# Forgetting attention in a two-block forward pass: the sums of squares of queries and keys, taken over partitions on TensorE or over columns on VectorE

**Trace summary.** How to read it: one execution, slowest core, us unless ns; L and a number is a source line. 1 busy time by engine, 2 the same in 40 slices (tenths; PEclk the granted TensorE clock), 3 DMA queues, 4 the chain that set the end, 5 groups by cost and what they waited for, 6 DMA issues and landing times.

```text
span 2949.8 us, 35645 instructions
## 1 busy us (share of the span) xinstructions
PE 2841.3 (96%) x14310; PEld 2302.4 (78%) x14310; DVE 1502.1 (51%) x1928; ACT 802.3 (27%) x1164; POOL 1069.0 (36%) x486
## 2 busy tenths in 40 slices
PE   7999999989999999999999999999997999999997
PEld 5887787767788888888878888888785777777776
DVE  7334614124665665556755566666537343344445
ACT  4221203222100000000244444333423333333332
POOL 4233584214343444434422222222236333333235
PEclk9999999999999999999999999999998999999998
DMA  3011221001111111111222222222122111111114
GB/s 142 29 36 72 92 101 50 29 22 43 43 43 50 50 43 50 43 50 46 98 65 75 68 65 62 62 65 61 53 100 79 37 36 36 36 41 42 40 36 153
DMA packets 99158, 173.09 MB, mean 59 GB/s; under 512 B 30640, under 2 KB 60240, under 8 KB 98896
## 3 DMA queue, kind: packets, MB, share of 16 engines
q1 hardware_dynamic: 91312, 144.92, 15.0%
q10 hardware_dynamic: 7200, 24.19, 2.2%
q0 software_dynamic: 512, 2.07, 0.2%
HBM read 152.21 MB, written 18.94 MB: 58 GB/s over the span
## 4 chain that ended last, share of the span: by engine, by line
PE 86%; DVE 6%; POOL 3%; ACT 2%; issue 2%; DMA 1%; ACTq 0%; DVEq 0%; POOLq 0%; SPq 0%
PE gemm L639 19%; PE gemm L640 18%; PE gemm L641 18%; PE small L639 3%; PE small L640 3%; PE small L641 3%; PE small L784 3%; PE small L1321 2%; PE small L1343 2%; PE small L1331 1%; PE small L810 1%; POOL w_lo L546 1%; PE small L926 1%; PE gemm L756 1%; PE small L1184 1%
## 5 line engine op out<-in xcount | busy, mean ns | idle before, releaser
L639 PE MATMUL gemm<-h_hi,w_hi 128*128 128x512 f32 x2560 | 1080.5, 422 | 51.3 <-DVE h_lo L2127 12.0
L640 PE MATMUL gemm<-h_lo,w_hi 128*128 128x512 f32 x2560 | 1017.0, 397 | 0.0
L641 PE MATMUL gemm<-h_hi,w_lo 128*128 128x512 f32 x2560 | 1016.3, 397 | 0.0
L544 POOL TENSOR_TENSOR w_hi<-w_raw,unit_col 128x1024 fp32r<-128x1024 f32 x180 | 351.6, 1953 | 1493.0 <-PE gemm L641 1263.8
L639 PEld LDWEIGHTS gemm<-h_hi,w_hi 128*128 128x128 f32 x2560 | 486.0, 190 | 162.8 <-issue 31.0
L641 PEld LDWEIGHTS gemm<-h_hi,w_lo 128*128 128x128 f32 x2560 | 483.8, 189 | 117.9
L640 PEld LDWEIGHTS gemm<-h_lo,w_hi 128*128 128x128 f32 x2560 | 486.4, 190 | 99.0 <-issue 6.0
L546 POOL TENSOR_TENSOR w_lo<-w_raw,w_hi 128x1024 fp32r<-128x1024 f32 x180 | 483.3, 2685 | 14.1
L605 POOL TENSOR_TENSOR w_hi<-w_raw,unit_col 128x1024 fp32r<-128x1024 f32 x32 | 60.6, 1894 | 339.9 <-PE gemm L641 339.8
L2353 DVE TENSOR_TENSOR norm<-gemm,norm 128x1024 f32<-128x1024 f32 x44 | 53.9, 1225 | 192.4 <-PE gemm L641 188.6
L640 PE MATMUL small<-act_lo,w_hi 128*128 128x512 f32 x352 | 139.1, 395 | 0.0
(11 more groups left out here) (427 smaller groups left out, 3901.4 us busy)
## 6 DMA issues: line engine op xcount, KB each, us to landing
w_raw<-w_stream SPq DMA_DIRECT2D x201, 512.0 KB, 3.2
x_spill<-xres ACTq DMA_DIRECT2D x16, 512.0 KB, 2.6
xres<-x_t SPq DMA_DIRECT2D x8, 512.0 KB, 8.6
xres<-x_t ACTq DMA_DIRECT2D x8, 512.0 KB, 5.9
xres<-g_rows SPq DMA_DIRECT2D x8, 512.0 KB, 3.7
norm<-g_rows SPq DMA_DIRECT2D x8, 512.0 KB, 3.8
mt_plane<-xres SPq DMA_DIRECT2D x8, 512.0 KB, 3.2
xres<-t_plane SPq DMA_DIRECT2D x8, 512.0 KB, 4.1
```

Source lines behind the costliest of these rows:

```text
L544: nc.gpsimd.tensor_tensor(whi[d][:, :, :], raw[s][:, :, :], unit, ALU.mult).then_inc(w_hi_done, 1)
L639: mm(dst, w_hi, a_hi, start=first, stop=False)
L640: mm(dst, w_hi, a_lo, start=False, stop=False)
L641: return mm(dst, w_lo, a_hi, start=False, stop=last)
```

**Timings so far.**

| what | before |
|---|---|
| time, median of 3 runs | 2954.59 us (2951.88 to 2956.6) |
| the profiled execution | 2951.75 us, span 2949.8 us |
| TensorE busy | 2841.3 us (96%) |
| VectorE busy | 1502.1 us (51%) |
| ScalarE busy | 802.3 us (27%) |
| GpSimd busy | 1069.0 us (36%) |
| 2300 to 2372 us, one head of forgetting attention | TensorE 71.12, VectorE 28.77, ScalarE 25.98, GpSimd 24.59 us busy |
| granted TensorE clock there | 1.00 |

**Reference program.**

```python
def rms_norm(x, g):
    xf = x.astype(jnp.float32)
    y = xf * lax.rsqrt(jnp.mean(xf * xf, axis=-1, keepdims=True) + EPS)
    return (y * g.astype(jnp.float32)).astype(x.dtype)

# shared_kv
k, v, f = jnp.split(rms_norm(h, kv_norm) @ kv_w, [FOX_WIDTH, 2 * FOX_WIDTH], axis=-1)
k = rms_norm(k.reshape(B, L, FOX_HEADS, HEAD_DIM), kv_k_norm)
# fox_mixer
q, z = jnp.split(h @ w_in, [FOX_WIDTH], axis=-1)
q = rms_norm(q.reshape(B, L, FOX_HEADS, HEAD_DIM), q_norm)
o = fox_attention(q, k, v, c)
o = o * jax.nn.silu(z.reshape(B, L, FOX_HEADS, HEAD_DIM))
return o.reshape(B, L, FOX_WIDTH) @ w_out
```

**Change tried.** The squares are no longer summed by matmuls. TensorE transposes the eight blocks of the key, then of the query, into `pa`, so that tokens lie on the partitions (`turn8`, at steps 41 and 45, in the first head 43 and 47). ScalarE squares each from `pa` into `N`. VectorE sums each over the columns of a block into `R_QK` by a reduction. The product with `R_H2` reads `R_QK` in SBUF where it read `pa` in PSUM, and the spread and the scaling of the key come at step 52 instead of 51. The semaphore `fx_ss` goes, and `fx_turned` comes.

```diff
@@ -332,7 +332,7 @@
         ch_ks, ch_r, ch_vn_mm, ch_vn, ch_s_mm, ch_s = (sem("ch_ks"), sem("ch_r"), sem("ch_vn_mm"), sem("ch_vn"),
                                                        sem("ch_s_mm"), sem("ch_s"))
 
-        fx_sq, fx_ss, fx_root, fx_qk = sem("fx_sq"), sem("fx_ss"), sem("fx_root"), sem("fx_qk")
+        fx_turned, fx_sq, fx_root, fx_qk = sem("fx_turned"), sem("fx_sq"), sem("fx_root"), sem("fx_qk")
         fx_v = sem("fx_v")
         share_mm, share_added = sem("share_mm"), sem("share_added")
         c_ready, c_out = sem("c_ready"), sem("c_out")
@@ -1361,16 +1361,19 @@
                             fox_out(g, q)
                     if h == FOX:
                         return
-                    if s == (46 if h else 44):
+                    if s == (41 if h else 43):
+                        pe.wait_ge(tile_out, EV_FOX + 4 * h + 1)
+                        if h:
+
+                            pe.wait_ge(fx_s, NB * h)
+                        else:
+                            pe.wait_ge(norm_root, NFOX + 1)
+                        turn8(pa, H[:, h % 2, :], fx_turned)
+                    if s == (45 if h else 47):
+                        pe.wait_ge(tile_out, EV_FOX + 4 * h + 2)
                         pe.wait_ge(fx_sq, 2 * h + 1)
-                        if h:
-
-                            pe.wait_ge(fx_s, NB * h)
-                        token_sums(pa[:, 0:NB], N[:, 0, :])
-                    if s == (48 if h else 46):
-                        pe.wait_ge(fx_sq, 2 * h + 2)
-                        token_sums(pa[:, NB:2 * NB], N[:, 1, :]).then_inc(fx_ss, 1)
-                    if s == 51:
+                        turn8(pa, yt[:, h, :], fx_turned)
+                    if s == 52:
                         pe.wait_ge(fx_rstd, 2 * h + 2)
                         spread(pa, rn[:, 0:NB]).then_inc(fx_wide, 1)
                     if s == (53 if h else 54):
@@ -1956,12 +1959,10 @@
                 A(tiny[:, 3, :], tiny[:, 3, :], ACT.Ln, bias=1.0).then_inc(gates_e, 1)
 
             def fox_square(h, j):
-                act.wait_ge(tile_out, EV_FOX + 4 * h + j + 1)
+                act.wait_ge(fx_turned, 2 * h + j + 1)
                 if h:
-                    act.wait_ge(fx_ss, h)
-                else:
-                    act.wait_ge(sq_added, SQ_FOX + 2 * KT)
-                A(N[:, j, :], (H[:, h % 2, :], yt[:, h, :])[j], ACT.Square).then_inc(fx_sq, 1)
+                    act.wait_ge(fx_rstd, 2 * h - 1)
+                A(N[:, j, :], pa, ACT.Square).then_inc(fx_sq, 1)
 
             for w in range(FOX + 1):
                 g, h = w - 1, w
@@ -1977,11 +1978,12 @@
                           pb[:, 0:2 * NB * FOX].rearrange("p (n a c) -> p n a c", n=NB, a=2), ACT.Copy).then_inc(gates_out, 1)
                     if w == 0 and s == 41:
                         tokens_root(NFOX, R_H)
-                        for j in range(2):
-                            fox_square(0, j)
                         fox_gates()
                         act.wait_ge(norm_wide, W_FOX + 1)
                         A(WIDE_FOX, pb, ACT.Copy).then_inc(wide_out, 1)
+                    for j in range(2):
+                        if h < FOX and s == 4 * j + (41 if h else 43):
+                            fox_square(h, j)
                     if w == 0 and s == 52:
                         act.wait_ge(cum_mm, C_MM + 2)
                         A(N[0:64, 2, 0:P], pb[0:64, P:2 * P], ACT.Copy).then_inc(c_out, 1)
@@ -2014,9 +2016,7 @@
                         else:
                             act.wait_ge(tile_out, EV_FOX + 4 * h + 4)
                             A(H[:, 2 + h % 2, :], H[:, 2 + h % 2, :], ACT.Silu).then_inc(z_gate, 1)
-                        if j < 2 and h:
-                            fox_square(h, j)
-                    if h < FOX and s == (48 if h else 47):
+                    if h < FOX and s == 49:
                         act.wait_ge(fx_rstd, 2 * h + 1)
                         A(R_QK, R_QK, ACT.Sqrt, bias=eps[:, 0:1], scale=1.0 / FOX_D).then_inc(fx_root, 1)
                     if h < FOX and s == 62:
@@ -2966,12 +2966,17 @@
                             half_scale(0, s - 52)
                             half_x(0, s - 52)
                         continue
-                    if s == 48:
-
-                        dve.wait_ge(fx_ss, h + 1)
-                        if h:
-                            dve.wait_ge(fx_wide, h)
-                        V.tensor_tensor(R_QK.rearrange("p (j n) -> p j n", j=2), pa[:, 0:2 * NB].rearrange("p (j n) -> p j n", j=2),
+                    for j in range(2):
+                        if s == 4 * j + (43 if h else 45):
+
+                            dve.wait_ge(fx_sq, 2 * h + j + 1)
+                            if h:
+                                dve.wait_ge(fx_wide, h)
+                            done(V.tensor_reduce(R_QK[:, NB * j:NB * (j + 1)], chunks(N[:, j, :]), AX_X, ALU.add))
+                    if s == (48 if h else 50):
+
+                        settle()
+                        V.tensor_tensor(R_QK.rearrange("p (j n) -> p j n", j=2), R_QK.rearrange("p (j n) -> p j n", j=2),
                                         R_H2.rearrange("p (a n) -> p a n", a=1).broadcast_to([P, 2, NB]), ALU.mult).then_inc(fx_rstd, 1)
                         dve.wait_ge(fx_root, h + 1)
                         done(V.reciprocal(R_QK, R_QK))
```

More of the change, by code:

```diff
@@ L1363, in at @@
                         return
-                    if s == (46 if h else 44):
-                        pe.wait_ge(fx_sq, 2 * h + 1)
+                    if s == (41 if h else 43):
+                        pe.wait_ge(tile_out, EV_FOX + 4 * h + 1)
                         if h:
                             pe.wait_ge(fx_s, NB * h)
-                        token_sums(pa[:, 0:NB], N[:, 0, :])
-                    if s == (48 if h else 46):
-                        pe.wait_ge(fx_sq, 2 * h + 2)
-                        token_sums(pa[:, NB:2 * NB], N[:, 1, :]).then_inc(fx_ss, 1)
-                    if s == 51:
+                        else:
[3 more added lines that the diff above has]
+                        pe.wait_ge(tile_out, EV_FOX + 4 * h + 2)
+                        pe.wait_ge(fx_sq, 2 * h + 1)
+                        turn8(pa, yt[:, h, :], fx_turned)
+                    if s == 52:
                         pe.wait_ge(fx_rstd, 2 * h + 2)
```

**Forecast.** TensorE's matmul stream was taken to set the time; 1.6 us freed plus 0.4 filled less 0.6 given back is about 1.4 us in seven heads, with the first gaining nothing or losing 1: about 9.5 us, 2945 us, from 2938 to 2954.

**Outcome.** Change in run time: -0.21%.

| | before | after |
|---|---|---|
| time, median of 10 runs each | 2953.88 us (2951.14 to 2960.72) | 2947.52 us (2944.24 to 2953.77) |
| the profiled execution's span | 2949.8 us | 2946.1 us |

The ratio is 0.9979, with a 95% interval of 0.9969 to 0.9989: the kernel became 0.21% faster, 6.4 us by the medians, and between 3.2 and 9.2 us by the interval.

What follows compares the result with a forecast made beforehand.

Steps and rivals of the forecast that it cites:

- removed and added work: TensorE, each head: two groups of sums at 1.68 us become two of transposes at 0.88 us, freeing 1.6 us per head.
- the key's transposes fill a wait: Before the last softmax row's transposes, whose weight load stood idle 0.60 us: about 0.4 us more gained per head.
- VectorE's new reductions cost nothing by themselves: Two reductions per head, about 1.22 us each, on VectorE, idle more than half of this stretch: no cost by themselves.
- part of the gain is waited away at the spread: TensorE reaches the spread at about 2367.0 us; VectorE's last product ends with GpSimd's w_lo split, so TensorE waits about 1 us.
- the give-back: At the spread: a wait of about 1 us where it was 0.4, so 0.6 us per head given back.
- Gains nothing or loses 1 us: The first head, whose chain is tighter: no gain, or a loss of 1 us.
- the strongest way to a slower kernel: Late reductions make the SBUF-only first product wait for GpSimd's split: TensorE stands about 2 us more per spread, 2958 us.
- The other side: Whole kernel: slower by over 0.2%, chance 0.07; its strongest way was put at 2958 us.

**Why the prediction was right in its direction, and 3 us too high in its gain.**

**The main cause.** The kernel became faster because the group that TensorE needs for one operand's norm became shorter: eight fp32 matmuls with a column of ones held up the stream of gemm matmuls for 1.94 us, eight transposes for 1.02 us, twice per head. TensorE's stream of gemm matmuls sets the time here, and the two groups stood in it. With only this exchange made in the kernel before, and the sums left out, the kernel took 2947.85 us against 2954.55, and 1.84 us less in the first head, where nothing waited behind it. With the spread (TensorE's transposes of the key's factors) moved back by four steps as well, so that it waited for nothing, the kernel took 2939.03 us, 1.99 us less per head: 1.84 for the exchange, and the rest the wait that stood at the spread before. The changed kernel took 2947.52 us against 2953.88.

**One later head.** Before, its window was 71.70 us. The exchange takes 1.84. The key's transposes come before those of the last softmax row, where TensorE waited for VectorE's probabilities, and fill that wait: 0.41 us, the difference between the exchange alone (69.71 us) and the changed kernel (69.30 us), both with the spread late; 0.38 of it shows at that row's first transposes, which stand between gemm matmuls 0.97 us apart before and 0.59 us apart after. The wait at the spread grew from 0.15 us, what is left of the 1.99, to 1.23, the changed kernel's 70.53 us less its 69.30 with a late spread; so 1.08 are given back. 71.70 - 1.84 - 0.41 + 1.08 = 70.53 us. The 0.15 agrees with the spread's own rows, 1.19 us between the gemm matmuls around it before and 1.03 with nothing to wait for.

**Right: removed and added work, but 0.2 us per head too small.** The prediction took 0.80 us off each group from the group's length in the chain of waits, 1.6 us per head. The rows of the groups do differ by 0.81 us, but the stream gained 0.92 us from each, 1.84 per head.

**Right: the key's transposes fill a wait.** It was put at 0.4 us per head, and the runs show 0.41.

**Right: VectorE's new reductions cost nothing by themselves.** Doing the key's reduction twice left the window at 70.53 us and the time at 2947.99 us.

**Right: part of the gain is waited away at the spread, because of GpSimd.** From the third tile's end to the spread 4.46 us passed before (2363.52 to 2367.98) and 4.44 after (2367.83 to 2372.27). In that time GpSimd splits the next tile's weights in two instructions, and VectorE's last product, from which the spread takes its factors, ends with the second of them. What TensorE does in between is free, and what it saves there is lost: with the exchange alone, where the second group stands behind the tile's end, only 0.93 of the 1.84 us came through. With the reciprocal in PSUM, so that the last product read only one operand from SBUF, the product took 0.17 us instead of 1.39, and the kernel 2940.11 us. The same product with both operands in SBUF also took 0.17 to 0.18 us where GpSimd was idle, as in the first head. The Trainium skill says the same in "SBUF — State Buffer", section "SBUF: two separate sides": VectorE with two SBUF inputs and a GpSimd operation that reads SBUF exclude each other for a whole instruction. By that rule such a product has to wait for the end of the GpSimd instruction that is running, and the traces agree: of the products of 16 columns with both operands in SBUF that started while GpSimd worked, more than 70 looked at in the eight kernels, each ended within 0.05 us of its end.

The change also moved the spread behind one more gemm step of 0.70 us. Counted at this fixed distance, the later head's 1.17 us are 0.47 by which its third tile ends earlier and 0.70 for that step. With the spread left where it was, the gain would by estimate have been 0.5 us per head; no run made the change without that move.

**The size that was off: the give-back.** The prediction put 0.6 us per head on it, as 1.0 us of wait after minus 0.4 before. It measured 1.08. The 0.4 was the idle time of the weight load, and the stream had lost only 0.15 us there; the wait after did show as 1.01 us of idle TensorE, but taking it away gave 1.23. This error of 0.5 us was half made up by the exchange, which was put 0.2 us too low, so that a later head gained 1.17 us and not 1.4. That the two errors point opposite ways is luck. The second head gained 1.72 us, 0.55 more: in the kernel before its window opens with TensorE waiting 0.72 us for VectorE's first softmax row (2308.41 us), and in the kernel after, where TensorE had stood at the spread just before, that wait is not there.

**The first head.** "Gains nothing or loses 1 us" was the estimate; it lost 2.2 us in the profiled execution. The reduction of the query's squares comes late there: it starts at 2296.56 us, 1.7 us after ScalarE's squares are there, behind the gates' sums, which VectorE adds first. The first product, which now reads only SBUF, then started during GpSimd's scaling of the weights and took 1.50 us. This was the mechanism that the prediction had named as the strongest way to a slower kernel, at work on one product in one head of eight. TensorE stood 2.31 us. By itself this stand leaves the first head 0.7 us longer, as foreseen: 36.04 and 36.06 us in two other executions with the same stand and a granted clock of 1.00, against 35.36 before. What the prediction did not have is the clock. In the execution of 37.56 us it fell after the stand, to a mean of 0.57 of the 2.4 GHz level over the 4 us that followed, so mostly 1.2 GHz, and that cost about 1.5 us more. A fourth execution, with 37.54 us and a mean of 0.60, shows the same. The Trainium skill says in "TensorE: Matmul & The Clock Gate", section "What's actually happening", that the gate has two levels, 2.4 and 1.2 GHz. The means between them agree with a fall for part of a stretch.

**The whole.** Seven heads times 1.17 us, 0.55 more for the second one, less 0.7 to 2.2 for the first, is 6.5 to 8.0 us, and the medians differ by 6.4, where 9.5 were forecast.

**The other side was near.** With the query's reduction done twice, 1.22 us more of VectorE's work, both products slipped by a GpSimd instruction in the later heads, and the kernel took 2965.01 us, 0.3% slower than before; its fastest executions, 2961.5 us, were slower too. So the outcome hangs on a margin: in the changed kernel that reduction ends at 2368.92 us, 0.81 us before the first of GpSimd's two splitting instructions does, with which the first product ends.

**Open.** The profiled executions also differ by 3.1 us before the change first acts (GpSimd's second split in forgetting attention starts at 2271.02 us before and at 2274.15 after), where no instruction changed. In the six other runs that mark lay between 2271.6 and 2277.1 us, so it looks like the difference between executions, but with one profiled execution of the kernel before this is not shown. It is as large as half of the effect, so that the windows of the heads say more here than one execution's span: the spans differ by 3.7 us, and by 6.8 us from that mark on. It was also not tested what decides whether the clock falls: behind equal stands it fell in some heads and executions and not in others.

**What to carry to other kernels.**

Where TensorE's stream sets the time, price small groups by what they hold up and not by their useful work: from the last gemm matmul ahead of a group to the first one behind it. Eight fp32 matmuls with one moving column cost 1.94 us in this way, eight transposes of the same blocks 1.02 us, and idle VectorE did the rest for nothing. Price a wait in the same way, and not by an idle time. Then look at the next fixed distance, here from a tile's end to the factors: work saved inside it is lost unless its consumer moves later as well, and moving the spread by three more steps was worth about 10 us, more than the change itself (2938.15 us is 16.4 us under its kernel before, the change alone 6.4 us under its own). Let small VectorE operations on a critical chain read one operand from PSUM while GpSimd works, for here they otherwise waited for the end of a whole GpSimd instruction.

**What the runs showed of the hardware that was not expected.**

- A product of 128x16 elements took 0.17 us with one operand in PSUM while GpSimd worked, and 0.17 to 0.18 us with both in SBUF while GpSimd was idle. With both in SBUF while GpSimd worked it took 0.26 to 2.00 us, each time to the end of GpSimd's running instruction. Adding 1.22 us ahead of such a chain moved its end by 1.9 us.
- The rows of a small group and the idle time before it differ from what the stream of gemm matmuls loses or gains. The exchange was worth 0.92 us where the groups' rows differ by 0.81; a stand of 1.01 us idle was worth 1.23 us; and 0.39 us of idle weight load was worth 0.15 us.
- TensorE's granted clock fell after stands of 2.31 to 2.33 us in two of four profiled executions, and after stands of 2.85 us in three of six heads of one execution (means of 0.50 to 0.71 over the 4 us that followed). The fall after 2.31 us cost 1.5 us, the ones after 2.85 us 1.6 to 2.8 us each.
